# Gates of one dense tile added to their cells in DRAM by indirect DMAs instead of one-hot matmuls

## What was changed

For tile 3 the one-hot matmuls, their factors, the evacuations and the stores go. In the first front phase, sixteen DMAs clear the tile's cells in the table. Its shares and the numbers of its cells are then made like those of a sparse tile, and GpSimd adds them to the cells by 128 indirect DMAs with an add, each of one value per partition, spread over visits 113 to 235; each group of 16 waits until those before it have landed. GpSimd makes remainders for 32 steps of the second half instead of 56, and VectorE takes the other 24, spread into its top-k work by a count of time. The gathers of activations run further ahead of their visits. The gate windows of tiles 4 and 5 move.

```diff
-GATES_AT = {SPARSE: 184, SPARSE + 1: 209, SPARSE + 2: 234}
-TURN_AT = {SPARSE: 161, SPARSE + 1: 171, SPARSE + 2: 179}
+SCATTERED = SPARSE
+HOT_TILES = range(SPARSE + 1, NT)
+GATES_AT = {SPARSE + 1: 192, SPARSE + 2: 222}
+TURN_AT = {SPARSE + 1: 178, SPARSE + 2: 189}
+ZERO_ROWS = 8
+PER_HEAD = TOPK
+SCATTER_FROM, SCATTER_TO = 113, 235
+ROW_US = 5.45
-MID_AT = {2: 2, 5: 3, 8: 3, 12: 4, 20: 4, 23: 2, 28: 4, 34: 4, 37: 2, 42: 3, 47: 3, 51: 2}
+MID_AT = {1: 2, 6: 3, 9: 3, 15: 4, 21: 4, 23: 2, 29: 4, 32: 14}
...
+        gate_cells = a["gates"].rearrange("i j (t o) -> (i j t) o", o=1)
...
-            if step < 56 or N_KEYS <= step < N_KEYS + 56:
+            if step < 56 or N_KEYS <= step < N_KEYS + 32:
                 by_pool[step] = len(by_pool) + 1
...
+            def clear_gates(c):
+                rows = slice((c - C_RET_QK) * ZERO_ROWS, (c - C_RET_QK + 1) * ZERO_ROWS)
+                if c == C_RET_QK:
+                    sp.wait_ge(S["zero_made"], 1)
+                sp.dma_start(a["gates"][rows, :, tile_cols(SCATTERED)].rearrange("i j t -> j i t"),
+                             scat_val[:, None, :].broadcast_to([P, ZERO_ROWS, P])).then_inc(S["zero_out"], 16)
...
                     load_chunk(q, c)
+                    if q == 0 and C_RET_QK <= c < C_RET_QK + N_KEYS // ZERO_ROWS:
+                        clear_gates(c)
...
+                    sp.wait_ge(S["scattered"], 16 * P)
...
             def pick_act(n):
+                c = n // CHUNK
+                if n % CHUNK == 0 and c >= 4:
+                    pool.wait_ge(a_in[c % 4], 16 * CHUNK * (c // 4))
...
+            def scatter(k):
+                if k == 0:
+                    pool.wait_ge(S["zero_out"], 16 * N_KEYS // ZERO_ROWS)
+                    pool.wait_ge(S["scat_ready"], 1)
+                if k and k % PER_HEAD == 0:
+                    pool.wait_ge(S["scattered"], 16 * k)
+                pool.indirect_dma_start(gate_cells, bass.IndirectOffsetOnAxis(ap=scat_idx[:, k:k + 1], axis=0),
+                                        scat_val[:, k:k + 1], None, compute_op=ALU.add
+                                        ).then_inc(S["scattered"], 16)
+            def acts_to(end):
+                nonlocal got
+                for m in range(got, end):
+                    pick_act(m)
+                got = max(got, end)
+
+            def fetch(n):
                 if n + SLOTS < VISITS:
                     pool.wait_ge(S["visit"], n + 1)
                     pick_v(n + SLOTS)
...
-            for step in range(N_KEYS, STEPS):
-                if step in by_pool:
-                    u_part(step)
-                    if mid < due:
-                        fetch(mid, 0, 2 * P)
-                        mid += 1
-                    due += MID_AT.get(step - N_KEYS, 0)
-            pool.wait_ge(S["sparse_ready"], 3)
+            for step in range(N_KEYS, N_KEYS + 32):
+                u_part(step)
+                if mid < due:
+                    acts_to(mid + 1 + 3 * CHUNK + 24)
+                    fetch(mid)
+                    mid += 1
+                due += MID_AT.get(step - N_KEYS, 0)
+            sent = 0
             for n in range(mid, 2 * P):
-                fetch(n, 0, 2 * P)
+                if n + SLOTS == 2 * P:
+                    pool.wait_ge(S["sparse_ready"], 3)
+                acts_to(min(2 * P, n + 1 + 3 * CHUNK + 24))
+                fetch(n)
+                due = P * max(0, n + 1 - SCATTER_FROM) // (SCATTER_TO - SCATTER_FROM)
+                while sent < min(P, due):
+                    scatter(sent)
+                    sent += 1
...
+            def spend(t, us):
+                nonlocal clock
+                if t < TILES[0]:
+                    return
+                clock += us
+                while clock >= ROW_US:
+                    u_parts(split)
+                    clock -= ROW_US - (1.25 if split - 1 in by_dve else 0.0)
...
+                if t == SCATTERED:
+                    dve.wait_ge(S["zero_out"], 16 * N_KEYS // ZERO_ROWS)
+                share = scat_val[:, :] if t == SCATTERED else chosen[:, 2, :] if t in DENSE else sgate[:, t, :]
...
+                if t == SCATTERED:
                     steps.settle()
+                    dve.tensor_scalar(scat_idx[:, :], paf[:, :], float(TOK), s["ptok"][:, t:t + 1], ALU.mult, ALU.add
+                                      ).then_inc(S["scat_ready"], 1)
+                    return
...
+            def mid_visits(count):
+                for _ in range(count):
+                    visits(1)
+                    spend(2, 1.45)
...
-            hot(SPARSE, 0)
-            hot(SPARSE, 1)
-            u_parts(N_KEYS + 56)
-            first_free = N_KEYS + 56
+            first_free = split - 1
```

More of the change, by code:

```diff
@@ L196, in encoder_program @@
                   for i, at in enumerate((0, 4 * KB, 8 * KB, 12 * KB, V0 + 19 * KB + 512))]
+        scat_val = sb("scat_val", V0 + 23 * KB + 512, [P, P])
+        scat_idx = sb("scat_idx", V0 + 24 * KB, [P, P], U32)
         v_raw = [sb(f"v_raw{k}", A0 + at * KB, [P, 1024]) for k, at in enumerate((32, 36, 16, 28))]
@@ L469, in store_part @@
                 n = N_KEYS // PARTS
-                for t in DENSE[:-1]:
+                for t in HOT_TILES[:-1]:
                     part = step - GATES_AT[t] - GATE_ROWS
                     if 0 <= part < PARTS:
-                        sp.wait_ge(S["gate_evac"], 32 * (t - SPARSE + 1))
+                        sp.wait_ge(S["gate_evac"], 32 * (t - HOT_TILES[0] + 1))
                         sp.dma_start(a["gates"][part * n:part * n + n, :, tile_cols(t)].rearrange("i j t -> j i t"),
@@ L587, in pick_act @@
             def pick_act(n):
+                c = n // CHUNK
+                if n % CHUNK == 0 and c >= 4:
+                    pool.wait_ge(a_in[c % 4], 16 * CHUNK * (c // 4))
                 pool.indirect_dma_start(a_got[:, n // P, n % P:n % P + 1], None, acts[n // P // 2],
                                         bass.IndirectOffsetOnAxis(ap=aidx[:, n // P, n % P:n % P + 1], axis=0)
[L590 to L597, removed]
+                                        ).then_inc(a_in[c % 4], 16)
+            def scatter(k):
[7 more added lines that the diff above has]
+                                        ).then_inc(S["scattered"], 16)
+            got = 0
+            def acts_to(end):
[4 more added lines that the diff above has]
+            def fetch(n):
                 if n + SLOTS < VISITS:
@@ L609, in _ @@
                 pool.wait_ge(act_out[k], 8 * N_KEYS)
-            for n in range(CHUNK):
-                pick_act(n)
+            acts_to(CHUNK)
             for n in range(1, SLOTS):
                 pick_v(n)
+            acts_to(3 * CHUNK)
             for n in range(FRONT_VISITS):
-                fetch(n, 0, 2 * P)
+                acts_to(min(2 * P, n + 1 + 3 * CHUNK + min(n, 24)))
+                fetch(n)
             mid, due = FRONT_VISITS, FRONT_VISITS
-            for step in range(N_KEYS, STEPS):
-                if step in by_pool:
-                    u_part(step)
-                    if mid < due:
-                        fetch(mid, 0, 2 * P)
-                        mid += 1
-                    due += MID_AT.get(step - N_KEYS, 0)
-            pool.wait_ge(S["sparse_ready"], 3)
-            for n in range(mid, 2 * P):
-                fetch(n, 0, 2 * P)
+            for step in range(N_KEYS, N_KEYS + 32):
[6 more added lines that the diff above has]
+            sent = 0
+            for n in range(mid, 2 * P):
+                if n + SLOTS == 2 * P:
+                    pool.wait_ge(S["sparse_ready"], 3)
+                acts_to(min(2 * P, n + 1 + 3 * CHUNK + 24))
+                fetch(n)
+                due = P * max(0, n + 1 - SCATTER_FROM) // (SCATTER_TO - SCATTER_FROM)
+                while sent < min(P, due):
+                    scatter(sent)
+                    sent += 1
             for k in range(2):
                 pool.wait_ge(act_out[k], 8 * STEPS)
-            for n in range(2 * P, 2 * P + CHUNK):
-                pick_act(n)
+            acts_to(2 * P + CHUNK)
             for n in range(2 * P, VISITS):
-                fetch(n, 2 * P, VISITS)
+                k = n - 2 * P
+                acts_to(min(VISITS, n + 1 + CHUNK + min(k + 1, CHUNK)))
+                fetch(n)
         @block.scalar
@@ L837, in hot_rows @@
             def hot_rows(t, g):
[L839 removed]
+                n, at = 32 * (t - HOT_TILES[0]) + g, t - HOT_TILES[0]
                 if n >= HOT:
                     act.wait_ge(S["gate_mm"], n - HOT + 1)
[L842 removed]
+                act.wait_ge(S["idx_ready"], at + 1)
                 for k in range(4):
@@ L950, in _ @@
                     t, first = window
-                    if first == 0 and t > SPARSE:
+                    if first == 0 and t > HOT_TILES[0]:
                         act.wait_ge(S[f"gate_out{t - 1}"], 16 * PARTS)
                     for g in range(first, first + 32 // GATE_ROWS):
```

(94 more changed lines are left out.)

31 lines of the change are left out of this document (16 added, 15 removed).

## The program it belongs to

```python
experts = jnp.take_along_axis(cand_idx..., best_pos, axis=-1)
gates = jax.nn.softmax(best_s.astype(jnp.float32), axis=-1)
def block(args):
    xt, e, g = args
    ue = u[e]
    a = jax.nn.gelu(jnp.einsum('td,tkd->tk', xt, ue))
    ve = v[e]
    return jnp.einsum('tk,tkd->td', g * a, ve)
```

## Baseline

| | before |
|---|---|
| median of three executions | 2395.46 us (2394.54 to 2402.84) |
| span of the profiled execution | 2404.3 us |
| PE busy | 2304.7 us (96%) |
| DVE busy | 1774.8 us (74%) |
| POOL busy | 1303.4 us (54%) |
| ACT busy | 1038.2 us (43%) |
| indirect DMAs of rows, L583 | 384, 1287 ns each |
| indirect DMAs of activations, L588 | 384, 1305 ns each |
| remainders on POOL, L579 (raw) | 94, 2772 ns each |
| remainders on DVE, L1906 (raw) | 122, 1224 ns each |
| gates to DRAM from `stage` | 16 of 1024 KB |

### Profiler output for the unedited kernel

How to read it: one execution, slowest core, us unless ns; L and a number is a source line. 1 busy time by engine, 2 the same in 40 slices (tenths; PEclk the granted TensorE clock), 3 DMA queues, 4 the chain that set the end, 5 groups by cost and what they waited for, 6 DMA issues and landing times.

```text
span 2404.3 us, 34451 instructions
## 1 busy us (share of the span) xinstructions
PE 2304.7 (96%) x12537; PEld 1977.2 (82%) x12537; DVE 1774.8 (74%) x3406; ACT 1038.2 (43%) x1815; POOL 1303.4 (54%) x892
## 2 busy tenths in 40 slices
PE   7979999999999989999999999999999999999998
PEld 7769999999876768887888888887787878888786
DVE  7663995454368787589999585684795788888887
ACT  5444454654334123242333574673673333333333
POOL 0001995000443645758787564585575588888860
PEclk9999999999999999999999999999999999999999
DMA  6534777767788666836666689878989899999994
GB/s 215 186 121 169 232 236 250 227 219 229 242 216 202 199 220 199 311 114 219 197 214 201 210 278 296 284 264 287 307 273 333 307 335 345 345 350 349 342 364 175
DMA packets 258296, 604.90 MB, mean 252 GB/s; under 512 B 37440, under 2 KB 119872, under 8 KB 257488
## 3 DMA queue, kind: packets, MB, share of 16 engines
q1 hardware_dynamic: 189120, 396.96, 50.3%
q0 software_dynamic: 67712, 201.61, 25.3%
q10 hardware_dynamic: 1296, 4.13, 0.6%
HBM read 527.35 MB, written 75.24 MB: 251 GB/s over the span
## 4 chain that ended last, share of the span: by engine, by line
PE 21%; POOL 16%; DVE 10%; issue 5%; DMA 3%; ACT 1%; DVEq 0%; ACTq 0%
PE ps L995 18%; POOL a_got L588 8%; POOL picked L583 7%; PE ps L1298 3%; DVE acc_odd L1855 1%; DVE acc L1855 1%; DMA raw<-in_experts 1%; DMA picked<-in_experts,vidx 1%; DVE one L1765 1%; DVE chosen L1790 1%; DVE ti L1709 1%; DVE ti L1718 1%; DVE rep L1710 1%; DMA raw_x<-in_experts 0%; DVE tv L1714 0%
## 5 line engine op out<-in xcount | busy, mean ns | idle before, releaser
L583 POOL DMA_INDIRECT picked<-in_experts,vidx x384 | 494.2, 1287 | 630.3 <-PE ps L995 220.5
L995 PE MATMUL ps<-ht_hi,sp_hi 128*128 128x256 f32 (+1 forms) x1760 | 584.3, 332 | 6.6 <-POOL sp_lo L579 5.7
L995 PE MATMUL ps<-ht_lo,sp_hi 128*128 128x256 f32 (+1 forms) x1760 | 577.3, 328 | 0.0
L995 PE MATMUL ps<-ht_hi,sp_lo 128*128 128x256 f32 (+1 forms) x1760 | 577.3, 328 | 0.0
L588 POOL DMA_INDIRECT a_got<-acts,aidx x384 | 501.0, 1305 | 118.0 <-issue 108.6
L579 POOL TENSOR_TENSOR sp_lo<-raw,sp_hi 128x1024 fp32r<-128x1024 f32 x94 | 258.9, 2772 | 282.8 <-ACT sp_hi L826 282.3
L995 PEld LDWEIGHTS ps<-ht_hi,sp_hi 128*128 128x128 f32 x1760 | 335.6, 191 | 34.7 <-POOL sp_lo L579 6.9
L995 PEld LDWEIGHTS ps<-ht_hi,sp_lo 128*128 128x128 f32 x1760 | 335.2, 190 | 29.1
L995 PEld LDWEIGHTS ps<-ht_lo,sp_hi 128*128 128x128 f32 x1760 | 335.7, 191 | 26.6
L834 ACT ACTIVATE act_g<-ps 128x256 f32<-128x256 f32 (+1 forms) x256 | 125.7, 491 | 514.8 <-PE ps L995 514.5
L995 PE MATMUL ps<-v_hi,w_hi 128*128 128x512 f32 x768 | 301.5, 393 | 12.1 <-DVE w_lo L1890 11.2
(11 more groups left out here) (217 smaller groups left out, 4065.9 us busy)
## 6 DMA issues: line engine op xcount, KB each, us to landing
raw<-in_experts SPq DMA_DIRECT2D x216, 512.0 KB, 4.2
v_raw<-in_experts SPq DMA_DIRECT2D x128, 512.0 KB, 5.9
raw<-in_front SPq DMA_DIRECT2D x104, 512.0 KB, 4.5
acts<-act_g SPq DMA_DIRECT2D x128, 256.0 KB, 3.4
act_in<-acts SPq DMA_DIRECT2D x128, 192.0 KB, 5.9
raw_x<-in_experts SPq DMA_DIRECT2D x40, 512.0 KB, 5.5
acts<-act_g SPq DMA_DIRECT2D x128, 128.0 KB, 2.0
gates<-stage SPq DMA_DIRECT2D x16, 1024.0 KB, 9.4
```

The source lines that it names most:

```text
L583: pool.indirect_dma_start(picked[n % SLOTS][:, :], None, v_rows, bass.IndirectOffsetOnAxis(ap=vidx[:, n // P, n % P:n % P + 1], axis=0)).t ...
L995: last = pe.matmul(out, l, r, start=start and k == 0, stop=stop and k == 2, skip_group_check=True)
```

## Expected

TensorE sets the pace in the second half of the u steps, but GpSimd falls short: a loss of about 38 us against 28 us won makes 10 us slower, 2405 us, range 2364 to 2445.

## On the chip

New time over old: 1.0589, so slower.

| | before | after |
|---|---|---|
| median | 2399.15 us (4 runs, 2394.54 to 2411.72) | 2545.57 us (4 runs, 2540.14 to 2549.32) |
| ratio | 1 | 1.0589, 95% interval 1.0558 to 1.062 |
| span of the profiled execution | 2404.3 us | 2538.3 us |
| first one-hot matmul | 1355.3 us (step 184) | 1405.0 us (step 192) |
| first matmul of the v phase | 1853.6 us | 1987.7 us |

The change makes the kernel slower by 5.9%. The v phase begins 134.1 us later, and the span is 134.0 us longer: all of the loss is made before the v phase. Little of it is made before the one-hot windows. Eight u steps without one-hots are 16 half steps of 2.74 us, 43.8 us, so step 192 of the kernel before would have begun at 1399.1 us; the changed kernel begins it at 1405.0.

The account below looks back on a forecast made before the run.

Parts of the forecast that it names:

- The side: Whole kernel: slower than before, by 10 us; chance of slower by over 0.5% put at 0.44.
- the path: Second half of u steps: late rows from GpSimd hold VectorE's program order, then the next u remainder, and TensorE with it.
- a loss of 38 us: Second half of u steps: time lost through GpSimd's shortage, about 38 us, set against 28 us won on TensorE.
- 28 us of one-hot matmuls: TensorE, second half of u steps: the tile's 32 groups at 0.89 us each go from its path, 28 us.
- GpSimd would be short by about 40 us: 1355 to 1865 us: 123 us of added DMAs plus some 15 us of waits, against 125 us idle and 28 us less time.
- 1.24 us of a gather and 0.3 us of pause for a scatter: GpSimd, 1355 to 1865 us: each added DMA priced like those already there; 80 more make 123 us.
- 125 us of idle GpSimd: 1355 to 1865 us: 249 DMAs with their pauses fill 385 of 510 us, leaving 125 us idle.
- the 35 gathers of activations that I took off: 1355 to 1865 us: some 35 fewer on GpSimd because sent earlier; with about 115 scatters, 80 more DMAs.
- the 24 remainders on VectorE are harmless: They fall where VectorE is nearly full, but TensorE has two steps of lead there and GpSimd is freed; no cost given.
- the seven waits for landed scatters: GpSimd, 1355 to 1865 us: seven waits on earlier scatters add some 15 us.
- the clearing of the cells costs little: First front phase: writing the cleared cells costs little, since TensorE waits for no weights there; no size given.
- The other side: Scatters go at the first gate window's shorter pitch, fit between visits, and 28 us stay won: 2370 us; faster 0.34.

## Looking back

### Why the prediction failed: GpSimd's free time was counted over the whole stretch, and the scatter was priced as a gather

The forecast was 2405 us, 10 us slower, in a range of 2364 to 2445; measured were 2545.57 us, 146 us slower than the kernel before. The side was right and so was the path; the size missed by far. The side alone says little, as the 10 us were what was left of two estimates, a loss of 38 us and a gain of 28.

**The main cause.** GpSimd is out of time in the two windows of 16 u steps in which TensorE makes the one-hot gates of the remaining two tiles: its DMAs and the pauses behind them fill 190.3 of 190.5 us of the first. Each visit there (VectorE adding one gathered expert row) needs two gathers by GpSimd, and the change puts a scatter of 2.24 us between them, pause included. The visit then takes 5.2 us of GpSimd instead of about 2.7 (103.6 us for 38 visits with the scatters left out), while TensorE's own work in the window, 113 us, asks for one every 3 us. VectorE waits for rows for 272 us instead of 39, and TensorE, whose next operands stand behind the visits in VectorE's program, waits with it. With the 128 scatters left out and all the rest of the change kept, the kernel took 2371.7 us; with each scatter replaced by GpSimd arithmetic of 2.78 us and no DMA it took 2587.25 us, with VectorE slowed somewhat as well. So the loss is GpSimd's time, not traffic.

**That 28 us of one-hot matmuls would leave TensorE's path: right.** From step 192 to the v phase the kernel before needs 454.5 us (1853.6 less 1399.1), the kernel without scatters 407.3 us (1823.6 less 1416.3). Of these 47 us, 28.5 are the 32 groups of one-hot matmuls at 0.89 us; the other 19 are mostly waits that the kernel before had in its last two windows (126.2 and 118.6 us from first to last one-hot, against 113 us). Whole runs show 35 us less than before in the same call (2406.73 less 2371.7), as some is given back ahead of step 192, 17 us in that profiled execution and 6 us in the changed kernel's.

**That GpSimd would be short by about 40 us: this is the step that failed, in two terms.** The first is the price. I took 1.24 us of a gather and 0.3 us of pause for a scatter; it took 1.87 us and its idle time, 2.24 in all. Leaving the add out gave 1.31 us, so the add is the reason. This is the smaller part: with plain writes in place of the adds, at 1.64 us each with idle time, the kernel still took 2495.4 us, 50 us less than with the adds and 124 us more than with no scatters, where I had put a loss of 38.

The second term is the larger. I took 125 us of idle GpSimd from 1355 to 1865 us as free for scatters wherever they fell. Idle time can't be carried from one stretch to another here: rows have five buffers, and a visit that waits soon stops TensorE (no run changed the number of buffers). The first window of before had 116 us, of which 70 DMAs took 75.4 us and 21 us of pauses; 19.6 us were free, and a window's worth of scatters, 38 at even 1.54 us, is 59 us. In the second window 64 DMAs took 92.2 and 19.2 us; under 5 us were free. Worked out by window, the shortage would have been (59 - 19.6) + (63 - 4.6) = 98 us at the gather's price, with the 38 and 41 scatters that the windows got, and at 2.24 us these ask for 177 us. The windows cost 155 us more than without scatters, 77.1 and 77.9. Nor did the 35 gathers of activations that I took off fall there: the two windows have 65 of them, and those of before had 67. The free time was elsewhere: the 15 scatters between the windows cost 3 us, and no cost is seen of the 17 ahead of the first. This is read stretch by stretch from two profiles; no run moved the scatters.

**That the 24 remainders on VectorE are harmless: right in the main.** The kernel that keeps them and leaves out the scatters is faster than before. Between 1060 us and its first one-hot its trace shows one wait of TensorE of 6.1 us for such a remainder, as the changed kernel's does; the longest wait for a remainder in that stretch before was 2.6 us, for one of GpSimd's.

**That the seven waits for landed scatters cost some 15 us: near.** GpSimd waited 10.2 us for them in five waits.

**That the clearing of the cells costs little: right.** The u steps begin at the same time: ScalarE starts on their first activations at 236.5 us after and 238.6 us before, though the sixteen clearing DMAs went out between 38.7 and 110.8 us. That the store of the removed tile's gates had crowded the queues late was said beside it; no run isolates this.

**The other side,** 2370 us if the scatters fitted between the visits, is about what the kernel showed with the scatters left out: 2371.7 us, though against 2406.73 us of the kernel before in that call, so 35 us less and not the 25 that 2370 us stood for. The gain was there; the scatters cost about six times as much as the matmuls that they replace (161.3 us between the two profiled executions and 174 us between the medians, against 28.5 us).

The Trainium skill, "DMA: Bandwidth & Descriptors", section "Anatomy of one DMA", puts the fixed 2 us of one DMA issued by GpSimd mostly down to the write receipt and calls descriptor generation "small, variable". In this stream of indirect DMAs GpSimd's part is not small: the trace shows it held 0.93 us at least for each, 1.87 us on average with an add, and this, not the landing, set the pace in the windows. The same page says in "SWDGE vs HWDGE vs iDMA" that an add during a DMA can only be issued from GpSimd; no run here tries another engine.

### What to carry to other kernels

An engine's idle time is a budget only inside the stretch in which it lies: before work is moved to an engine, take its busy time, pauses included, in each stage where the new work will be issued, and not the share over the phase. Price a new kind of DMA by its own issue time on GpSimd: one with an add took 1.87 us, the same without 1.31. And where one engine's program order mixes work that feeds the critical engine with work that waits for a third, delay in the third is paid nearly in full once the third has no time left: 155 us for 177 in the two windows.

### What the runs showed of the hardware

- Issuing an indirect DMA of 128 single values to DRAM took GpSimd 1.31 us on average as a plain write and 1.87 us with an add (shortest 0.97 and 1.56 us). The pause of 0.3 us follows either.
- TensorE's granted clock was 0.87 and 0.85 of full speed (a mean of its levels of 1.2 and 2.4 GHz) in the two windows full of gaps, and 1.00 in both with the scatters left out. After the gap of 9.19 us the first eight one-hot matmuls took 2.08 us, against 1.07 us for eight that begin at 1512.98 us. TensorE was busy for 136.0 us in the first of these windows, and for 113.6 us with as many matmuls and no scatters. I don't count it as a cause of its own, since GpSimd fills the window and the spans follow GpSimd's time; no run separates the two.
- The start of step 192 moved by 6 us in the changed kernel and by 17 us with the scatters left out. Most of this difference is there before any scatter: the last load of the second front phase went out at 991.4 us in the changed kernel and at 995.3 to 1004.1 us in the four others, whose programs are the same up to there. What sets it was not isolated; up to 13 us in these spans are of this kind.
- Beside subtractions on GpSimd, VectorE's factors `hot_b` took 888 ns each, against 686 ns beside the scatters.
